# Where 128 parts of background matmul go: eight more behind the convolution, one less per step of the scan

## The chip, the cores and the metric

One core of a Trainium2 chip runs the whole program. The metric is the device time of one execution in microseconds (us), as the median of several. Engines are named as in the profile: PE (TensorE matmul), PEld (its weight loads), DVE (VectorE), ACT (ScalarE), POOL (GpSimd), SP (SyncE, which here only issues DMAs).

## The reference, cut to what matters

Two trunk layers run over 128 context tokens and 512 latent tokens (five blocks of 128). In each layer a mixing sublayer has four branches and a gate on each:

```
(a_u, a_v, b_val, b_gate, c_r, c_k, c_v, c_wd, c_ad, c_gd, d_q, d_k, d_v) = split_cols(h @ w_in)
o_a = gmlp_spatial_gate(gelu(a_u), gelu(a_v), ...)
o_b = conformer_conv(b_val, b_gate, ...)     # depthwise, 31 taps, then layernorm and silu
o_c = rwkv7_bidir(c_r, c_k, c_v, ...)        # a scan in both directions, then a norm over each head
o_d = attention(d_q, d_k, d_v, ...)
proj  = einsum('blnw,nwd->blnd', stack(o_a, o_b, o_c, o_d), w_branch)
gates = sigmoid(h @ w_gate + b_gate)         # 640 tokens x 1024 by 1024 x 4096
out   = einsum('blnd,blnd->bld', gates, proj) @ w_out
```

A mixture of experts follows. The gates need only h, so their matmuls can run at any time between the product with w_in and the projection.

## The kernel before

Each engine has its own instruction list, written by hand; the lists meet in semaphores. In a layer the order is: modulation, h, the product with w_in, the gMLP branch, the convolution, its layernorm ("LN"), attention over five blocks, the scan in five steps (`STEPS`), the norm behind the scan, then projection, w_out, router and experts.

**Parts.** The gate product is cut into 64 units (`UNITS`): unit i takes 128 gate columns and one half (320) of the tokens. Each unit is two parts, so `PARTS` holds 128 of them. A part is 12 matmuls of 320 columns: four tiles of the contraction, each as high x high, low x high and high x low in the split fp32r form. The first part of a unit also runs 16 small matmuls of the next modulation (`micro_rows`), and in odd units two more (`micro_columns`). `behind(lo, hi)` on PE runs the parts lo to hi in the place where it is called, so that PE has work while DVE and ACT do something that it waits for. ACT follows with `behind_out` (when a unit closes: a sigmoid into `stage`, a small copy; behind an even unit also `round_chunk`, which rounds the weights of the next chunk), DVE with `rests_behind` and POOL with `rest_of_chunk`. Two units share a chunk of weights; chunk q needs the low half of its split, `wg_lo = wg - wg_hi`. POOL makes it for the first `POOL_CHUNKS` chunks (L752), DVE for the others (L1704).

**Places.** Constants say how many parts stand behind what:

- `GMLP_PARTS` behind the wait for the gMLP norm (L971),
- `CONV_PARTS` between the transposes of the convolution's input and those of its output (L988). There DVE runs 62 operations over 655 columns (L1795, L1797), two for each tap, one after the other,
- `LN_PARTS` (L995), then `ATT_PARTS` for each block of attention,
- `STEP_PARTS` for each of the five steps of the scan,
- what is left of 128 behind the norm (L1195).

A place begins and ends at `closed(n)`: the next n at which a unit is complete. So whether a place starts at an even or an odd n moves parts between neighbours.

**A step of the scan** has these places for parts, in PE's order. `wa`: L1064, while DVE and ACT make the decays. `B`: L1075, while DVE makes the four scaled operands; then 16 transposes. `T`: L1082, while ACT and DVE copy the transposes. Then the small products `n_mm`, the gram matrices, and `N`: L1109. Then six levels of a triangular inverse (L1127), each a small product, a copy on ACT, a second product and a subtraction on DVE, with one part or two in each. Then the tail, without parts: products with the state, `u`, `sa` and the new state (L1162 to L1189), and DVE's sums (L1978 to L1996). The next step's `wa` products may run before DVE's sums are done.

DVE's `rests_behind` for the parts of `T` stands between the first form of the inverse (L1936) and the masks on the gram matrices (L1938 to L1942); PE's first level waits for the first of these masks. `rests_behind` for the parts of `B` stands ahead of the copies of the transposes (L1924).

Of the kernel before, what the change touches and what calls it, by code (L numbers as in the profile page):

```python
# [68 lines left out]
STEPS = [(0, 0), (1, 4), (2, 3), (3, 2), (4, 1)]  # L69


GMLP_PARTS, CONV_PARTS, LN_PARTS, ATT_PARTS, STEP_PARTS = 4, 26, 4, 5, 13
WA_PARTS = 2
LEVELS_FROM = 7
CONV_AT = GMLP_PARTS
# [2291 lines left out]
```

## Time and profile before

| | before |
|---|---|
| time, median of 3 runs | 2879.74 us (2872.77 to 2880.46) |
| the profiled execution's own time | 2854.98 us |
| its span, first to last instruction | 2853.4 us |
| busy: PE, PEld, DVE | 2353.5, 2001.2, 1413.5 us |
| busy: ACT, POOL | 1008.0, 248.5 us |
| mean granted TensorE clock | 0.889 of 2.4 GHz |

The granted clock is a share of 2.4 GHz: 1.00 is 2.4 GHz, 0.50 is 1.2 GHz, and a value between is a stretch with some of both. An engine's busy time counts its instructions alone, without its waits. Matmuls are pipelined, so starts are a better guide than durations of single ones.

### The profile page before, as it was taken

The numbers are of one execution on the slowest core, as the hardware profiler recorded it, in microseconds if no ns is written. First come the engines' busy times: TensorE is split into PE (matmuls) and PEld (weight loads), VectorE is DVE, ScalarE is ACT, GpSimd is POOL, SyncE is SP. The second block draws the span as 40 slices with busy tenths as digits, with TensorE's granted clock in tenths as the row PEclk, the third lists the DMA queues.
The fourth block names the chain that finished last, engine by engine and source line by source line (L and its number), as shares of the span: only waits on it lengthen the run. The fifth ranks groups of instructions, "written<-read, shape, count | busy, mean of one in ns | idle before, by whom it ended". The sixth has DMA issues, their size and how long they took to land.

```text
span 2853.4 us, 47907 instructions
## 1 busy us (share of the span) xinstructions
PE 2353.5 (82%) x19252; PEld 2001.2 (70%) x19252; DVE 1413.5 (50%) x1713; ACT 1008.0 (35%) x1448; POOL 248.5 (9%) x221
## 2 busy tenths in 40 slices
PE   4998689999997984999459896899999889669880
PEld 2787678888885673777248786888888847557770
DVE  2225724434345544888252285344443464548873
ACT  3113333222221123777231333332222201347772
POOL 0002111101110002000100121111100100100001
PEclk7998799988999987999769997999888989689995
DMA  7114232222324406999712242232322253179986
GB/s 313 59 59 142 85 88 91 90 79 83 104 89 193 173 30 239 396 397 396 290 71 89 93 141 62 88 92 94 93 81 73 71 227 134 70 293 396 393 339 250
DMA packets 102272, 467.04 MB, mean 164 GB/s; under 512 B 12160, under 2 KB 28800, under 8 KB 75008
## 3 DMA queue, kind: packets, MB, share of 16 engines
q1 hardware_dynamic: 81792, 352.36, 34.1%
q0 software_dynamic: 10320, 75.91, 7.3%
q10 hardware_dynamic: 9936, 35.66, 3.1%
q8 instruction: 156, 2.56, 0.4%
q14 instruction: 68, 0.56, 0.1%
HBM read 389.95 MB, written 94.90 MB: 170 GB/s over the span
## 4 chain that ended last, share of the span: by engine, by line
PE 57%; issue 19%; DVE 9%; ACT 6%; DMA 6%; POOL 3%; DVEq 0%; SPq 0%; ACTq 0%; POOLq 0%
PE ps L846 54%; ACT we_hi L1586 3%; PE ps L849 3%; DVE we_lo L2165 2%; POOL wg_lo L752 2%; DMA x_kept<-x 1%; DMA arena<-expert_out,slots 1%; POOL expert_rows L820 1%; DMA expert_out<-rows 1%; DVE arena L2195 1%; DMA rests_last<-hz_lo 1%; DMA arena<-expert_rows 0%; DVE wg_lo L1704 0%; DVE arena L2210 0%; DMA arena<-in_experts 0%
## 5 line engine op out<-in xcount | busy, mean ns | idle before, releaser
L846 PE MATMUL ps<-arena 64*64 64x64 f32 (+3 forms) x6608 | 423.3, 251 | 32.5 <-DMA arena<-in_wbranch 12.6
L846 PEld LDWEIGHTS ps<-arena 64*64 64x64 f32 (+2 forms) x6608 | 325.4, 146 | 131.3 <-issue 111.1
L2165 DVE TENSOR_TENSOR we_lo<-arena,we_hi 128x2048 fp32r<-128x2048 f32 x150 | 339.2, 2289 | 91.1 <-ACT we_hi L1586 91.1
L846 PE MATMUL ps<-hz_hi,wg_hi 128*128 128x320 f32 x1024 | 342.6, 335 | 24.7 <-DMA rests_last<-hz_lo 19.0
L846 PE MATMUL ps<-hz_hi,wg_lo 128*128 128x320 f32 x1024 | 324.0, 316 | 0.0
L1586 ACT CAST we_hi<-arena 128x2048 fp32r<-128x2048 f32 x150 | 282.1, 1911 | 0.9 <-DMA arena<-in_experts 0.7
L849 PE MATMUL ps<-fix,arena 128*128 128x128 f32 x836 | 134.7, 306 | 164.3 <-DMA arena<-expert_rows 65.7
L846 PE MATMUL ps<-rests,wg_hi 128*128 128x320 f32 x768 | 244.2, 318 | 0.0
L849 PEld LDWEIGHTS ps<-fix,arena 128*128 128x128 f32 x836 | 108.6, 157 | 189.0 <-DMA arena<-expert_rows 65.9
L846 PEld LDWEIGHTS ps<-hz_hi,wg_hi 128*128 128x128 f32 x1024 | 199.6, 195 | 39.7 <-issue 21.4
L846 PEld LDWEIGHTS ps<-hz_hi,wg_lo 128*128 128x128 f32 x1024 | 200.1, 195 | 0.0
L846 PE MATMUL ps<-wz_hi,hz_hi 128*128 128x512 f32 (+1 forms) x480 | 181.1, 377 | 17.3 <-DVE x L1680 17.3
L846 PE MATMUL ps<-wz_hi,hz_lo 128*128 128x512 f32 (+1 forms) x480 | 181.0, 377 | 0.0
L846 PE MATMUL ps<-w_lo,hz_hi 128*128 128x512 f32 (+1 forms) x480 | 179.9, 375 | 0.0
L846 PE MATMUL ps<-we_hi,te_hi 128*128 128x512 f32 x400 | 159.3, 398 | 8.8 <-DVE te_lo L2170 8.8
L846 PE MATMUL ps<-we_lo,te_hi 128*128 128x512 f32 x400 | 158.4, 396 | 0.0
L846 PE MATMUL ps<-we_hi,te_lo 128*128 128x512 f32 x400 | 158.3, 396 | 0.0
L846 PEld LDWEIGHTS ps<-rests,wg_hi 128*128 128x128 f32 x768 | 151.2, 197 | 0.0
L752 POOL TENSOR_TENSOR wg_lo<-ring,wg_hi 128x1024 fp32r<-128x1024 f32 x32 | 77.4, 2419 | 772.8 <-ACT wg_hi L1409 772.8
L1535 ACT COPY arena<-ps 128x512 f32<-128x512 f32 x60 | 35.2, 587 | 280.6 <-PE ps L846 280.6
L1797 DVE SCALAR_TENSOR_TENSOR x<-x,cols 128x655 f32<-128x655 f32 x120 | 132.1, 1142 | 2.1
L1696 DVE TENSOR_TENSOR w_lo<-ring,wz_hi 128x2048 fp32r<-128x2048 f32 x24 | 55.0, 2292 | 141.9 <-ACT wz_hi L1384 141.9
(304 smaller groups left out, 4075.0 us busy)
## 6 DMA issues: line engine op xcount, KB each, us to landing
arena<-in_experts SPq DMA_DIRECT2D x150, 1024.0 KB, 8.7
ring<-in_stream SPq DMA_DIRECT2D x26, 2048.0 KB, 9.3
ring<-in_gate_stream SPq DMA_DIRECT2D x64, 512.0 KB, 3.9
arena<-in_mod_stream SPq DMA_DIRECT2D x128, 256.0 KB, 3.0
expert_rows<-in_stream POOLq DMA_DIRECT2D x50, 512.0 KB, 4.2
arena<-expert_rows SPq DMA_DIRECT2D x50, 512.0 KB, 7.0
expert_out<-rows ACTq DMA_DIRECT2D x50, 512.0 KB, 8.2
gates<-arena SPq DMA_DIRECT2D x128, 160.0 KB, 3.0
```

Source lines behind the costliest of these rows:

```text
L752: nc.gpsimd.tensor_tensor(wg_lo[q % 2], wg[q % 2], wg_hi[q % 2].bitcast(F32), ALU.subtract).then_inc(pool_split, 1)
L820: pool.indirect_dma_start(rows_dram, to, hm[:, b, :], None).then_inc(rows_sent, 16)
L846: return nc.tensor.matmul(out, lhsT, rhs, start=start, stop=stop)
L849: return nc.tensor.transpose(out, in_, ident)
L1535: nc.scalar.copy(Xc.rearrange("p g t -> p (g t)"), bank(0)).then_inc(xm_done, 1)
L1586: nc.scalar.copy(we_hi[n % HIS], raw[n % RAW]).then_inc(piece_hi, 1)
L1696: V.tensor_tensor(half_in(w_lo, v), half_in(ring, v), wz_hi[v % 2].bitcast(F32), ALU.subtract).then_inc(wlo_done, 2)
L1797: ins = V.scalar_tensor_tensor(cacc[f], src, cw[:, f, t:t + 1], cacc[f], ALU.mult, ALU.add)
L2165: V.tensor_tensor(we_lo[n % RAW], raw[n % RAW], we_hi[n % HIS].bitcast(F32), ALU.subtract).then_inc(piece_split, 1)
L2195: V.tensor_tensor(te_hid[i % 2], te_silu[i % 2], ps[:, (i % 2) * 512 + FF:(i % 2) * 512 + 2 * FF], ALU.mult).then_inc(hid_done, 1)
```

## The change

```
-GMLP_PARTS, CONV_PARTS, LN_PARTS, ATT_PARTS, STEP_PARTS = 4, 26, 4, 5, 13
+GMLP_PARTS, CONV_PARTS, LN_PARTS, ATT_PARTS, STEP_PARTS = 4, 34, 4, 5, 12
```

All else follows from it. Worked out with `closed` and `level_parts`, for each layer:

| place | before | after |
|---|---|---|
| behind the convolution | parts 4 to 29 (units 2 to 14) | parts 4 to 37 (units 2 to 18) |
| LN, attention | 4, 26 | 4, 26, in the same places, four units later |
| steps 0 to 4 | 12, 14, 12, 14, 12 parts | 12 each |
| first unit of steps 0 to 4 | 30, 36, 43, 49, 56 | 34, 40, 46, 52, 58 |
| behind the norm | 4 parts | none |
| chunks split by POOL | 16 | 18 |

| step before | wa | B | T | N | levels 0 to 4 | level 5 |
|---|---|---|---|---|---|---|
| 0, 2 and 4 | 1 | 3 | 2 | 0 | 1 each | 1 |
| 1 and 3 | 2 | 4 | 0 | 1 | 1 each | 2 |

After the change all five steps have the first of these rows, and all of them start with an even unit, as steps 0 and 4 did before. Step 2 before has the same row, but starts with an odd unit: its two parts in T are unit 45, which is odd, while in steps 0 and 4 T holds an even unit, whose end brings the rounding of a chunk on ACT and its split on DVE.

## Rows read from the trace of the kernel before

**Rows 1.** The chain of work that ended last: shares of the span by engine

```profile
PE 57%; issue 19%; DVE 9%; ACT 6%; DMA 6%; POOL 3%; DVEq 0%; SPq 0%; ACTq 0%; POOLq 0%
```

**Rows 2.** Stretches of layer 0: us, busy PE, PEld, DVE, ACT, POOL; clock; DMA

```profile
256.00:310.00 54.00, 53.88 (x532) 51.12 (x532) 51.64 (x47) 15.95 (x41) 14.44 (x6) 0.99 0.53 158
310.00:326.00 16.00, 0.00 (x0) 0.00 (x0) 15.70 (x16) 2.81 (x4) 2.34 (x1) 0.64 0.05 17
...
605.28:625.30 20.02, 19.33 (x133) 18.32 (x134) 2.89 (x6) 2.49 (x4) 0.00 (x0) 0.57 0.03 9
...
866.50:883.22 16.72, 11.07 (x94) 9.99 (x94) 15.98 (x18) 3.11 (x8) 0.00 (x0) 0.94 0.25 88
```

**Rows 3.** Instructions in order of time around layer 0's convolution: start, us, engine, line

```profile
258.74 67.21 DVE L1797 SCALAR_TENSOR_TENSOR x<-x,cols 128x655 f32<-128x655 f32 x60
...
303.36 2.41 POOL L752 TENSOR_TENSOR wg_lo<-ring,wg_hi 128x1024 fp32r<-128x1024 f32 x1 [5.85 <-ACT wg_hi L1409]
311.60 2.34 POOL L752 TENSOR_TENSOR wg_lo<-ring,wg_hi 128x1024 fp32r<-128x1024 f32 x1 [5.84 <-ACT wg_hi L1409]
...
326.00 2.40 PE L849 MATMUL ps<-fix,x 128*128 128x128 f32 x10 [16.12 <-DVE x L1797]
```

**Rows 4.** The tap operation over both layers: shortest, median, longest in ns

```profile
L1797 DVE SCALAR_TENSOR_TENSOR x<-x,cols x120: 889/900/3094, 258.7 to 1724.8; 128x655 f32<-128x655 f32 x120
```

**Rows 5.** DVE's last operation of each step: five of layer 0, two of layer 1

```profile
538.03 0.62 DVE L1985 TENSOR_TENSOR scan_state_out<-scan_state_scaled,small 128x128 f32<-128x128 f32 x2
...
624.68 0.62 DVE L1985 TENSOR_TENSOR scan_state<-scan_state_scaled,small 128x128 f32<-128x128 f32 x2
...
704.41 0.62 DVE L1985 TENSOR_TENSOR scan_state<-scan_state_scaled,small 128x128 f32<-128x128 f32 x2
...
788.49 0.62 DVE L1985 TENSOR_TENSOR scan_state<-scan_state_scaled,small 128x128 f32<-128x128 f32 x2
...
865.88 0.62 DVE L1985 TENSOR_TENSOR scan_state<-scan_state_scaled,small 128x128 f32<-128x128 f32 x2
...
2024.48 0.62 DVE L1985 TENSOR_TENSOR scan_state<-scan_state_scaled,small 128x128 f32<-128x128 f32 x2
...
2104.43 0.62 DVE L1985 TENSOR_TENSOR scan_state<-scan_state_scaled,small 128x128 f32<-128x128 f32 x2
```

**Rows 6.** The chain in order of time, steps 1 to 4: start, us, what

```profile
544.13 11.15 PE ps L846 x98
...
575.55 12.44 PE ps L846 x240
...
605.28 11.98 PE ps L846 x80
...
630.29 8.72 PE ps L846 x68
...
656.82 12.74 PE ps L846 x242
...
684.43 12.57 PE ps L846 x80
...
739.04 12.75 PE ps L846 x242
...
769.10 11.97 PE ps L846 x80
...
794.10 8.84 PE ps L846 x70
...
813.38 2.22 DVE wg_lo L1704
...
825.54 12.44 PE ps L846 x240
...
853.16 7.80 PE ps L846 x80
```

**Rows 7.** PE in order of time, step 3: the first product behind wa

```profile
711.09 1.89 PE L846 MATMUL ps<-arena,scan_sums 128*128 128x256 f32 x8
```

## The prediction, made before the change was run

> **What bounds the kernel now.** I read the chain of work that ended last first. PE holds 57% of it, DVE 9%, ACT 6% [rows 1], so a part taken from PE can be worth its full time, but only where PE is what the others wait for. Hence the second view, stretches between events, one by one.
>
> Behind the convolution PE works without a break up to 310 and then has nothing for 16.0 us, while DVE is busy for 15.70 of them [rows 2]. PE's next work, ten transposes, waited 16.12 us for the taps [rows 3]. So here DVE is the bound, and the hole is room for parts. How many fit: POOL splits one chunk for every two units, at 303.36 and 311.60 [rows 3], 8.24 us for four parts, 2.06 us a part at 2.4 GHz. Eight parts are 16.5 us. They fill the hole to the last 0.4 us.
>
> Behind the norm it is the other way round: of 16.72 us DVE is busy for 15.98, PE for 11.07 [rows 2]. PE's four parts there cover nothing that anyone waits for. Taking them away gives 0. (If DVE's chain were not there they would be worth 4 x 2.06 = 8.2 us.)
>
> The scan is PE's, mostly. From the ends of the steps [rows 5], each start plus 0.62, steps 1 to 4 of layer 0 take 86.6, 79.7, 84.1 and 77.4 us; step 2 of layer 1 takes 80.0. I cut each at three starts of the chain: the first product behind wa, the first level, the tail [rows 6, 7].
>
> | us | wa | B, T, N | levels | tail |
> |---|---|---|---|---|
> | step 1 (14 parts) | 5.5 | 31.4 | 29.7 | 20.0 |
> | step 2 (12, starts odd) | 5.0 | 26.5 | 27.6 | 20.6 |
> | step 3 (14) | 6.1 | 28.0 | 30.1 | 20.0 |
> | step 4 (12, starts even) | 5.0 | 31.4 | 27.6 | 13.3 |
>
> For example step 4: 794.10 - 789.11, 825.54 - 794.10, 853.16 - 825.54, 866.50 - 853.16.
>
> **The change, part by part.** Its table says that every step becomes a step 4. So the column by column difference to the row of step 4 is the price, except in the tail, which has no parts and which the edit doesn't touch.
>
> *Levels.* Steps 1 and 3 lose one part of level 5: 27.6 - 29.7 = -2.1 and 27.6 - 30.1 = -2.4 us. This is the true gain of the change in the scan, one part's price each.
>
> *wa.* Steps 1 and 3 lose one part there too. PE waits in this place for DVE and ACT: step 1 with two parts takes 5.5, of which step 4 with one saves at most 0.5, and that is the copying of the state that only step 1 has. I take 0. Step 3, which came to it with a late PE, took 6.1: -1.1.
>
> *B, T, N.* Five parts stand in these three places in every step, before and after, but their order changes. In steps with an even unit in T, DVE splits a chunk (813.38, 2.22 us [rows 6]) between the inverse's first form and the mask for which PE's first level waits; queued behind it are the masks, and behind them all six levels. Step 2, with the split elsewhere, has 26.5 where step 4 has 31.4. So step 2 loses 4.9, step 3 loses 31.4 - 28.0 = 3.5, step 1 nothing. Part of this may be a stretch at 1.2 GHz that comes and goes, and no row here has this form without it. I bound it by the nearest group at that clock, the ten transposes: 2.40 us of work [rows 3], which would be 1.2 less at 2.4 GHz. So -1.2 a step is the lower bound, 0 the upper. I take -0.5 for each of steps 1 to 3, -1.5.
>
> *Steps 0 and 4, LN and attention.* The same parts in the same places, 0.
>
> *Convolution.* PE's 16.5 us lie in the hole. But POOL's splits come along: 9 instead of 7 of them while DVE does taps. A tap takes 900 ns, and up to 3094 ns [rows 4]; 60 taps take 67.21 us where 60 x 0.90 is 54.0, so the seven splits cost (67.2 - 54.0) / 7 = 1.9 us each, by the longest tap 3.09 - 0.90 = 2.2. I take 2.1. The eighth split starts at 311.60 + 8.24 = 319.8, surely among the taps: +2.1. The ninth starts at 328.1, and the taps then end at 326.0 + 2.1 = 328.1. It comes as they finish; I take 0, the other end is +2.1.
>
> The Trainium skill says on the page "SBUF — State Buffer", section "Who interferes with whom", that a DVE operation with two SBUF inputs and a GpSimd operation that reads SBUF exclude each other for the whole instruction. By that rule a blocked tap would wait for all 2.4 us of the split, +2.4 where I take +2.1; the trace, with 3.09 us for the longest tap, lies slightly below, and the rule speaks against this change as the row does.
>
> *Clock behind the convolution.* The ten transposes run at 1.2 GHz after the hole, 2.40 us [rows 3]. With a hole of 328.1 - 326.4 = 1.7 us they may run at 2.4 GHz, which halves them: 0 to -1.2. I take -0.5; what follows is DVE's chain.
>
> *DMAs.* A unit brings its loads and its store wherever it runs. SP's queue keeps its order; behind the convolution the pace stays one unit in 4.1 us, at which the DMAs were 0.53 busy [rows 2], so nothing is late. The last gates are stored during step 4 instead of the norm, which nobody waited for.
>
> **Sum per layer:** convolution +2.1, clock -0.5, step 1 -2.1, step 2 +4.9, step 3 -1.1 + 3.5 - 2.4 = 0.0, stretch at 1.2 GHz -1.5, norm 0: +2.9. Two layers: +5.8, say +6 us. Against the profiled execution's 2854.98 (span 2853.4 and 1.6 around it) that is 2861. The median of the runs stands 24.8 us above the profiled execution, so for a median I put the 6 us on 2879.74: **2886 us**. With all bounds low a layer is 2.1 - 1.2 - 2.1 + 4.9 - 1.1 + 3.5 - 2.4 - 3.6 = +0.1, with all high 4.2 - 2.1 + 4.9 + 0.0 + 1.1 = +8.1 (step 3's wa unchanged). This case reaches from 0 to +16 us, 2880 to 2896.
>
> **The rivals.**
>
> *The order costs nothing* (0.15). Step 2 keeps its 26.5 and step 3 its 28.0, because DVE's split hides. Then a layer is +2.1 - 0.5 - 2.1 - 1.1 - 2.4 = -4.0, together -8: 2872. For it: that is one split in a long chain. Against: 31.4 in step 4, the very form that all take.
>
> *Every part counts* (0.06). Eight parts leave the scan and the norm and PE is the bound: -8 x 2.06 x 2 = -33, +4 for the splits: 2851. Against: the norm's 15.98 of 16.72 us on DVE, and the wa column.
>
> *The clock in the tails.* Steps 1, 2 and 3 have tails of 20.0 to 20.6 us, step 4 one of 13.3, with the same instructions (x80 in 11.98 against 7.80 [rows 6]). In step 1's tail the granted clock is 0.57 [rows 2], mostly 1.2 GHz. What decides is not in the parts of the tail, for there are none; the waits of PE ahead of it may. *Fewer tails at 1.2 GHz* (0.10): as all steps now have the form of step 4, all tails might run at 2.4 GHz, -6.7 each; with three tails fewer 6 - 20 = -14, with all six -34: 2852. *More of them* (0.17), the rival on the other side: the tail of step 4 falls to 1.2 GHz. It decides from one tail on: 6 + 6.7 = +13, 2893; with step 4 in both layers +19, 2899.
>
> The Trainium skill, page "TensorE: Matmul & The Clock Gate", section "Terms", puts the loss at the time at the lower clock times one half. Step 1's tail has (1 - 0.57) / 0.5 x 20.02 = 17.2 us of it, an estimate of 8.6 us lost. The difference of the tails, 6.7, is less, and the row decides.
>
> **How the numbers follow.** No change of under 0.3% (8.6 us) can be told from none in this kernel. My case has 0.52: within 0.34, slower 0.18. Order costs nothing, 0.15: within 0.12, faster 0.03. Every part 0.06 faster. Fewer tails at 1.2 GHz 0.10 faster, more of them 0.17 slower. Faster 0.19, within 0.46, slower 0.35. The range 2866 to 2900 reaches to one or two changed tails on either side and leaves out about 0.06 for every part, 0.06 each for the far ends of fewer and of more tails at 1.2 GHz.
>
> **What would show it.** The wait of the ten transposes for the taps shrinks from 16.12 to about 2 us; the 60 taps take 69 us, or 71 if the ninth split falls among them. POOL makes 36 splits. Steps 1, 2 and 3 show about 31 us from wa to the first level and 27.6 us of levels, and a wg_lo split of DVE in the chain of each. The norm stays at 16.7 us. I am wrong in mechanism if step 2 stays at 80 us with a tail of 20, if the norm shortens by more than 1 us, or if the tails, not these columns, carry the difference.

## The result, and the profile after

| | before | after |
|---|---|---|
| median, 20 runs each, taken in turn | 2863.84 us (2829.89 to 2882.23) | 2880.84 us (2867.23 to 2898.64) |
| the profiled execution's own time | 2854.98 us | 2891.87 us |
| its span | 2853.4 us | 2890.3 us |
| mean granted TensorE clock of it | 0.889 | 0.874 |

After to before is 1.0094, 95% interval 1.0066 to 1.0121: slower, by more than the 0.3% that can be told. That ratio is one of means and leaves out seven of before's twenty executions, the longest; over all 20 and 20 the means differ by 19.4 us, 0.7%. My number for after was 2886 and the range 2866 to 2900 holds it, but 0.46 of my chance lay on "within 0.3%" and 0.35 on slower, and the difference is about three times the 6 us that I added up. The span shows at once that two things are in it: time, and clock.

Behind the convolution, which is what the change is about, the profile after answers to [rows 2] and [rows 3]. Stretches of after (us, busy PE, PEld, DVE, ACT, POOL; clock; DMA): the taps, the former hole, and the norm.

```profile
257.10:311.00 53.90, 53.90 (x537) 51.47 (x537) 53.07 (x48) 16.04 (x39) 14.88 (x6) 1.00 0.53 161
311.00:327.67 16.67, 14.80 (x139) 13.87 (x138) 16.37 (x15) 5.02 (x13) 4.97 (x3) 1.00 0.57 170
...
893.69:910.41 16.72, 4.35 (x12) 3.49 (x12) 15.98 (x18) 0.37 (x2) 0.00 (x0) 0.60 0.00 0
```

Instructions of after in order of time around layer 0's convolution:

```profile
258.31 69.31 DVE L1797 SCALAR_TENSOR_TENSOR x<-x,cols 128x655 f32<-128x655 f32 x60
...
319.26 2.41 POOL L752 TENSOR_TENSOR wg_lo<-ring,wg_hi 128x1024 fp32r<-128x1024 f32 x1 [5.85 <-ACT wg_hi L1409]
327.52 2.35 POOL L752 TENSOR_TENSOR wg_lo<-ring,wg_hi 128x1024 fp32r<-128x1024 f32 x1 [5.84 <-ACT wg_hi L1409]
...
327.67 1.32 PE L849 MATMUL ps<-fix,x 128*128 128x128 f32 x10 [1.88 <-DVE x L1797]
```

PE fills the hole (14.80 of 16.67 us) and waits 1.88 us where it waited 16.12. The taps take 69.31 us for 67.21: the eighth split of POOL falls among them, the ninth at 327.52 comes as they end. The norm takes the same 16.72 us with PE busy for 4.35 of them instead of 11.07.

The scan is where the time went. DVE's last operation of each step of layer 0 in after, which answers to [rows 5]:

```profile
550.17 0.62 DVE L1985 TENSOR_TENSOR scan_state_out<-scan_state_scaled,small 128x128 f32<-128x128 f32 x2
...
636.43 0.29 DVE L1985 TENSOR_TENSOR scan_state<-scan_state_scaled,small 128x128 f32<-128x128 f32 x1 [0.16 <-DVE scan_state L1985]
...
721.55 0.62 DVE L1985 TENSOR_TENSOR scan_state<-scan_state_scaled,small 128x128 f32<-128x128 f32 x2
...
806.99 0.62 DVE L1985 TENSOR_TENSOR scan_state<-scan_state_scaled,small 128x128 f32<-128x128 f32 x2
...
893.07 0.62 DVE L1985 TENSOR_TENSOR scan_state<-scan_state_scaled,small 128x128 f32<-128x128 f32 x2
```

Steps 1 to 4 take 85.9, 85.4, 85.4 and 86.1 us, where before had 86.6, 79.7, 84.1 and 77.4. The chain of after in order of time through step 2 (start, us, what) answers to the second step of [rows 6]:

```profile
641.72 8.84 PE ps L846 x70
650.56 1.75 PE ps L849 x16
652.30 4.09 PE ps L846 x40
...
656.98 0.60 ACT wg_hi L1409
...
657.92 0.59 ACT arena L1530
...
659.14 0.69 DVE arena L1930
...
661.00 2.22 DVE wg_lo L1704
663.22 1.21 DVE x L1730
...
664.66 8.73 PE ps L846 x126
...
673.44 12.44 PE ps L846 x240
...
701.05 12.97 PE ps L846 x80
```

The split of DVE (L1704) stands in the chain, as expected, and PE's first level follows the mask behind it at 664.66. The same step in stretches:

```profile
641.72:656.50 14.78, 14.78 (x138) 14.01 (x142) 9.82 (x19) 7.81 (x15) 0.00 (x0) 1.00 0.33 94
656.50:664.66 8.16, 5.85 (x88) 4.61 (x83) 6.09 (x6) 2.00 (x4) 4.04 (x4) 1.00 0.50 151
664.66:673.40 8.74, 8.73 (x126) 7.96 (x126) 2.71 (x3) 0.58 (x1) 1.77 (x2) 0.61 0.26 92
673.44:701.05 27.61, 26.53 (x518) 24.07 (x519) 10.32 (x15) 6.12 (x14) 3.57 (x4) 1.00 0.31 93
701.05:722.17 21.12, 20.43 (x133) 19.35 (x134) 1.76 (x5) 2.47 (x3) 0.00 (x0) 0.54 0.09 30
```

What I had not seen: PE is without work for 2.3 us of the stretch up to 664.66, and directly behind it the clock is 0.61. Step 2 of before has the same two pieces, the way to the first level and the first level itself:

```profile
630.29:651.25 20.96, 20.56 (x214) 18.57 (x214) 14.22 (x24) 9.16 (x18) 4.05 (x4) 1.00 0.42 125
651.25:656.82 5.57, 5.48 (x126) 5.02 (x125) 2.11 (x3) 0.59 (x1) 1.77 (x2) 1.00 0.81 235
```

After needs 22.94 and 8.78 us for them (641.72 to 664.66 to 673.44). So of the 5.2 us that this step lost, 2.0 lie ahead of the first level, where the split is, and 3.2 in the level behind it, at the lower clock.

One correction of words: the start that my prediction calls "the first level" (825.54 in step 4, here 673.44) is that of the second level's first product; the first level begins at 664.66. The cut is at the same instruction in every step and every kernel, so the differences stand. I keep it, and call the two stretches "up to the cut" and "levels" from here on; the first level lies ahead of the cut.

**All ten steps by column.** Each step is cut at the same three starts in every trace and summed over both layers; there are two more traces of before and one of after (below). "At 1.2 GHz" counts the time at the lower level; a long tail is one of over 18 us; step 0's wa stands in "all else", with everything outside the steps.

| us | wa | up to the cut (of it at 1.2 GHz) | levels | tails (long ones) | all else | span |
|---|---|---|---|---|---|---|
| before | 42.9 | 300.7 (47.8) | 285.3 | 175.6 (6) | 2049.0 | 2853.4 |
| before, 2nd | 41.8 | 305.8 (61.4) | 285.3 | 195.5 (8) | 2048.4 | 2876.8 |
| before, 3rd | 42.8 | 300.3 (47.8) | 285.2 | 176.5 (6) | 2056.9 | 2861.8 |
| after | 41.0 | 324.4 (88.0) | 276.2 | 188.0 (7) | 2060.7 | 2890.3 |
| after, 2nd | 41.0 | 318.8 (75.1) | 276.1 | 195.9 (8) | 2057.8 | 2889.6 |
| difference of the means | -1.5 | +19.3 | -9.1 | +9.4 | +7.8 | +25.9 |
| my sum | -2.2 | +13.8 | -9.0 | 0 | +3.2 | +5.8 |

### The profile page after: what moved, and what is told of

It is laid out like the page before. It is cut to its first block, busy times and chain, and to the rows that moved or that the text cites. A ratio compares the mean times of both kernels' runs of the same rounds, so it can differ in the third digit from the quotient of the medians.

```text
span 2890.3 us, 47899 instructions
## 1 busy us (share of the span) xinstructions
PE 2396.0 (83%) x19252; PEld 2037.2 (70%) x19252; DVE 1420.2 (49%) x1709; ACT 1001.7 (35%) x1444; POOL 253.6 (9%) x225
## 4 chain that ended last, share of the span: by engine, by line
PE 56%; issue 19%; DVE 9%; ACT 6%; DMA 5%; POOL 3%; DVEq 0%; SPq 0%; ACTq 0%; POOLq 0%
PE ps L846 54%; ACT we_hi L1586 3%; PE ps L849 3%; POOL wg_lo L752 2%; DVE we_lo L2165 2%; DMA x_kept<-x 1%; DMA arena<-expert_out,slots 1%; DMA expert_out<-rows 1%; POOL expert_rows L820 1%; DVE wg_lo L1704 1%; DVE arena L2195 1%; DMA rests_last<-hz_lo 1%; DMA arena<-expert_rows 0%; DVE x L1730 0%; DVE arena L2210 0%
## 5 line engine op out<-in xcount | busy, mean ns | idle before, releaser
L752 POOL TENSOR_TENSOR wg_lo<-ring,wg_hi 128x1024 fp32r<-128x1024 f32 x36 | 86.8, 2411 | 770.2 <-ACT wg_hi L1409 770.2
L1797 DVE SCALAR_TENSOR_TENSOR x<-x,cols 128x655 f32<-128x655 f32 x120 | 136.8, 1181 | 2.1
L1950 DVE TENSOR_TENSOR arena<-arena,ps 128x512 f32<-128x512 f32 x50 | 34.3, 687 | 190.1 <-PE ps L846 190.1
```

What stands on the lines that cost most here:

```text
L752: nc.gpsimd.tensor_tensor(wg_lo[q % 2], wg[q % 2], wg_hi[q % 2].bitcast(F32), ALU.subtract).then_inc(pool_split, 1)
L1797: ins = V.scalar_tensor_tensor(cacc[f], src, cw[:, f, t:t + 1], cacc[f], ALU.mult, ALU.add)
L1950: V.tensor_tensor(Tc, Tc, by_problem[2], ALU.subtract).then_inc(tc_done, 1)
```

## The experiments

Times are medians; each was run in turn with the kernel before, and a ratio is to that. For the executions I also worked out the time at 1.2 GHz, 2 x (1 - clock) x span. Over the executions of one kernel, 1 us more of it goes with 0.34 us more time; a fit with one such slope and one constant for each kernel leaves 3.8 us over 144 executions (three of over 3,500 us, far off their kernels, are left out). The constants, all read at the same 650 us, are what I call "at equal clock": after stands there at before + 5.8 us (95%: +-2.4). This takes out also the slow stretches that a kernel brings on itself, so it is a second view and not the verdict.

**1. The convolution's half alone.**

```
-GMLP_PARTS, CONV_PARTS, LN_PARTS, ATT_PARTS, STEP_PARTS = 4, 26, 4, 5, 13
+GMLP_PARTS, CONV_PARTS, LN_PARTS, ATT_PARTS, STEP_PARTS = 4, 30, 4, 5, 13
```

> The conv half alone: 30 parts behind the convolution where before has 26, STEP_PARTS stays 13, so the four parts come from the norm and the steps keep their numbers of parts (12, 14, 12, 14, 12), though they start two units later. My theory (only PE's parts where PE is waited for count): the hole behind the taps shrinks from 16 to about 8 us, the eighth POOL split costs 2.1 us among the taps, the norm stays 16.7 us, the steps keep 77 to 87 us each: +2 us a layer, +4 in all against before. Rival 'every part counts': four parts leave the norm at 2.06 us each, -8.2 a layer, -16 in all. Rival 'the ninth split is the whole loss of the change': no difference to before at all here. Whatever the tails of the steps do to the clock adds 6.7 us for each tail that changes its level.

2875.57 us (9 runs), ratio 1.0092 (1.0052 to 1.0131), where the expectation was +4. At equal clock it is before + 0.8 us (+-3.2). Its trace agrees with that second number: a span of 2858.1, 300.8 us up to the cut, 285.3 of levels, 8 long taps in each layer for 7, a wait of 10.05 us ahead of the transposes and the norm 16.7. So four parts of 2.06 us taken away behind the norm bring nothing, and "every part counts" is refuted. But the executions that were timed lost 17 us, nearly the ratio of the whole change and with the steps' order as before; the trace doesn't show where: it was this version's fastest run. A second trace was to catch it:

> The version with 30 parts behind the convolution and 13 per step once more, since its first trace was its fastest execution (2859.68) while its median was 2875.57. If what this version loses over my columns lies in the stretches at 1.2 GHz, this trace has the same columns at equal clock, about 2861 + 0.34 x (us at 1.2 GHz - 650), and where it is near the median 7 or more tails at 1.2 GHz where the first trace had 5. If the loss is somewhere else, the clock's sum stays at 660 and another stretch is longer by 15 us.

2862.53 us, 646.6 us at 1.2 GHz and five long tails (the first trace has four; the expectation says five). It is again a fast one. The columns of the steps are those of before, but "all else" is 2064.6 and 2060.9 us in the two traces, where before has 2048.4 to 2056.9. Why the timed runs had more time at 1.2 GHz (702 us on average, before 647) stays open, and with it how much of the change's own 17 us comes from this half.

**2. The change with two parts less behind the convolution**, so that every step starts with an odd unit.

```
-GMLP_PARTS, CONV_PARTS, LN_PARTS, ATT_PARTS, STEP_PARTS = 4, 34, 4, 5, 12
+GMLP_PARTS, CONV_PARTS, LN_PARTS, ATT_PARTS, STEP_PARTS = 4, 32, 4, 5, 12
```

> The change with 32 instead of 34 parts behind the convolution: the steps have 12 parts each as in the change, two parts run behind the norm, and every step starts one unit earlier, with an odd unit. So the unit in T is odd and DVE's split of a chunk stands ahead of the transposes' copies and not between the inverse's first form and the masks. My theory: wa to the first level takes 26.5 us in all ten steps (31.7 after the change), so -5 a step, about -50 against the changed kernel and, with the same number of slow tails as before, 27.6 of levels in each and one or two splits more among the taps, about -25 to -35 against before. Rival 'the order costs nothing': 31.5 in all steps as after the change, 0 against it. Rival 'the clock decides': the sum of us at 1.2 GHz follows the tails, and the gain here is 6.7 times the difference in slow tails whatever the columns do.

2827.8 us, ratio 0.9908 (0.9872 to 0.9944): faster than both. The chain through its step 3, the answer to step 2 of after above:

```profile
708.03 8.72 PE ps L846 x68
716.76 1.75 PE ps L849 x16
718.50 5.33 PE ps L846 x106
...
723.86 0.59 ACT arena L1530
...
725.08 0.69 DVE arena L1930
...
725.80 1.23 DVE arena L1936
...
727.08 7.40 PE ps L846 x132
...
734.51 2.51 PE ps L846 x40
```

From wa to the cut it is 26.47 us for 31.72, with no split in the chain and the first level right behind the inverse. The column sums to 272.7 us in place of 321.6 and the tails, seven long ones, to 187.8 in place of 192.0. The medians differ by 53 us, the traces by 71 (this one is the version's fastest execution): 49 of them sit in this column, where the order of DVE's work was to put them, 4 in the tails and 18 outside the steps, in "all else", which I had not expected. "The order costs nothing" is refuted, and so is "the clock decides".

Not every step has 26.5: three of the ten have 3 to 7 us at 1.2 GHz there. Step 3 and step 2 in this trace, without and with:

```profile
708.04:734.51 26.47, 26.04 (x338) 23.58 (x339) 16.32 (x26) 9.72 (x19) 5.83 (x6) 1.00 0.50 149
624.64:654.29 29.65, 29.22 (x338) 26.33 (x339) 16.33 (x26) 9.72 (x19) 5.81 (x6) 0.88 0.43 133
```

The same instructions, and 3.2 us more at a clock of 0.88. That is the price of such a stretch in this place, which I had bounded at 1.2.

**3. Only the place of DVE's split.** In the changed kernel:

```
-rests_behind(closed(part + 5), closed(part + 6))
 dve.wait_ge(gram_mm, now.next("gram_mm"))
 masked_gram(gb, 0, 0).then_inc(gram_done, 1)
 masked_gram(gb, 1024, 1).then_inc(gram_done, 1)
 dve.wait_ge(gram_mm, now.next("gram_mm"))
 masked_gram(gk, 2048, 0).then_inc(gram_done, 1)
+rests_behind(closed(part + 5), closed(part + 6))
```

> The changed kernel with one line moved on DVE: the rests_behind for the parts of T comes behind the last mask of the first gram matrix and no longer ahead of it, so that the 2.22 us split isn't between the inverse's first form and the mask for which PE's first level waits. My theory: wa to the first level falls from 31.7 by at least the split's own 2.2 and at most to the 26.5 of step 2 before, -2.2 to -4.9 in each of ten steps, -22 to -49 us against the changed kernel. Rival 'the order costs nothing': within 3 us of the changed kernel, the column stays at 31.5. Rival 'the clock': the column falls but tails now at 2.4 GHz fall to 1.2 (or the other way), 6.7 us each, and the total goes with their number.

2856.04 us, ratio 1.0004 (0.998 to 1.0027): one line takes 25 us off the changed kernel and brings it level with before. The column up to the cut is 296.0 us for 321.6; levels and wa are as in after, the tails 181.3 us with six long ones. Step 2 of this version, and in it the first level, for which after needed 8.78 us:

```profile
629.35:656.52 27.17, 26.35 (x340) 23.90 (x341) 18.68 (x27) 10.40 (x19) 5.83 (x6) 1.00 0.43 125
650.69:656.52 5.83, 5.79 (x127) 5.31 (x127) 4.37 (x4) 0.59 (x1) 1.78 (x2) 1.00 0.74 225
```

31.72 against 27.17: 2.9 of the 4.5 us are the first level, 8.78 us at a clock of 0.61 and 5.83 at 1.00, and 1.6 are the way to it, 22.94 for 21.34, somewhat less than the split's own 2.2. Four of the ten steps have it so; the other six still have 6.8 to 13.7 us at 1.2 GHz and take 30.1 to 33.6 us. In four of those, steps 0 and 4 of both layers, the slow stretch is still the first level (8.7 us), with no split ahead of it. So the split isn't the only thing that the clock falls behind. At a clock of 1.00 the column is 0.7 us above the 26.5 of experiment 2; ACT's rounding, 0.60 us ahead of the copy (L1409 in after's chain above), still stands there.

**4. The other way round for single steps.**

```
-GMLP_PARTS, CONV_PARTS, LN_PARTS, ATT_PARTS, STEP_PARTS = 4, 26, 4, 5, 13
+GMLP_PARTS, CONV_PARTS, LN_PARTS, ATT_PARTS, STEP_PARTS = 4, 28, 4, 5, 13
```

> 28 parts behind the convolution, STEP_PARTS 13: one unit more than before there, two parts left for the norm, and the scan's first unit is odd. Units of steps move by one, so steps 0 and 4 have the odd unit in T and step 2 the even one. My theory: steps 0 and 4 lose 4.9 us each from wa to the first level (31.5 to 26.5), step 2 gains 4.9 (26.5 to 31.5), steps 1 and 3 stay; no extra or one extra split among the taps (0 to +2.1): -3 to -5 a layer, -6 to -10 in all against before. Rival 'the order costs nothing': 0 to +4. Rival 'the clock': whatever tails change, 6.7 us each.

2850.81 us, ratio 0.9967 (0.993 to 1.0004), at equal clock before - 6.7 (+-2.6). Up to the cut, steps 0 and 4 have 26.5 us in both layers, step 2 31.6 and 34.3. The time of these three steps goes with the parity of the unit in T, in both directions. Steps 1 and 3, which were to stay, didn't: step 1 fell from 31.4 to 28.0 us and step 3 rose from 28.0 to 29.6 and 31.3, for their first units changed parity too.

**5. No unit in T at all**: 33 parts behind the convolution, which rounds the places so that every step has 2, 4, 0, 1 parts, one in levels 0 to 4 and none in level 5.

```
-GMLP_PARTS, CONV_PARTS, LN_PARTS, ATT_PARTS, STEP_PARTS = 4, 34, 4, 5, 12
+GMLP_PARTS, CONV_PARTS, LN_PARTS, ATT_PARTS, STEP_PARTS = 4, 33, 4, 5, 12
```

> 33 parts behind the convolution, STEP_PARTS 12: places round to whole units so that every step has the form with 2 parts in wa, 4 in B, none in T, 1 in N, one in levels 0 to 4 and none in level 5; two parts are left for the norm. No split of DVE stands between the inverse's first form and the masks. My theory: wa to the first level takes 28.0 us where the clock stays (as step 3 before) and 31.4 where a slow stretch falls in, the levels 25.5 to 27.6, wa 5.0 to 6.1. Against the changed kernel -2.4 to -5.8 a step, -24 to -58 us; so near the version with 32 parts (-55). Rival 'order costs nothing': -2.1 a step or less from level 5 alone, -20 us. Rival 'the clock decides': us at 1.2 GHz near 700 and no gain beyond that.

2855.94 us, ratio 1.0004 (0.9974 to 1.0034). The columns came as expected (28.0 up to the cut in every step, levels 26.5 to 27.5), but all ten tails are long, 20.3 to 22.7 us. Levels and tail of step 2:

```profile
657.88:685.33 27.45, 24.65 (x507) 22.36 (x507) 11.46 (x16) 5.34 (x11) 4.39 (x4) 1.00 0.31 98
685.33:707.84 22.51, 21.82 (x133) 20.69 (x134) 1.76 (x5) 2.47 (x3) 0.00 (x0) 0.50 0.00 1
```

The tails sum to 217.7 us, 26 more than in after. "The clock decides" holds in part: -25 us against after, at the low end of the -24 to -58 that I expected; the column up to the cut gave 42 us, and the tails took 26 back. Level 5 without a part leaves PE idle for 2.8 us of 27.45 (1.1 in after's step 2).

**6. A part in the tail.** The last part of each step goes from the levels to just ahead of PE's wait for u:

```
-behind(*level_parts(part, lev))
+if lev < INNER:
+    behind(*level_parts(part, lev))
...
+behind(*level_parts(part, INNER))
```

> The changed kernel with each step's last part (that of level 5) moved on PE from the levels into the tail, to just ahead of the wait for u; ACT's sigmoid of it moves along, behind the copies of u. The work is the same. Theory 'PE's gaps ahead of and in the tail lower the clock': with 2.06 us of dense matmuls in the tail the tails stay at 2.4 GHz, the levels take 25.5 to 27.6 and the tail 13.3 to 15.4 in place of 20.8; with seven slow tails fewer that is up to -47 us against the changed kernel, and us at 1.2 GHz fall from about 700 to about 580. Rival 'the tail is slow by what ran up to it, not by its own gaps': the same number of slow tails, 0 to +2.1 a step (the part at half clock costs 4.1), 0 to +20 us. Rival 'the part is only hidden': -2.1 in levels, +0 in tail where PE waits for u anyway, -20 us at unchanged clock.

2905.68 us, ratio 1.0153 (1.0112 to 1.0193). Step 2's levels and tail:

```profile
672.78:699.27 26.49, 24.65 (x506) 22.34 (x507) 10.32 (x15) 5.34 (x11) 3.55 (x4) 1.00 0.30 94
699.27:718.58 19.31, 18.62 (x146) 17.92 (x147) 1.17 (x3) 3.26 (x6) 0.00 (x0) 0.73 0.13 36
```

The levels give back only 1.1 us a step, the tail still begins at 1.2 GHz and comes back to full clock only in its second half, and all ten tails take 19.3 to 21.0 us. Both hopes fell: the tail isn't kept at 2.4 GHz by work put inside it, and the part isn't hidden there. The other columns rose as well, up to the cut to 330.3 us and wa from 41.0 to 46.4. The same in the version of experiment 2:

> The same move of the last part into the tail in the version with 32 parts behind the convolution, whose tails were slow in 7 of 10 steps in its profiled execution. If the gaps in the tail lower the clock: up to -47 us against that version. If not: 0 to +20 us, with 7 or so slow tails. If the part fills PE's wait at the level-5 end: -20 us at the same clock.

2840.0 us, 12 more than without the move, ten long tails.

**7. The best version once more**, with the line of experiment 3 moved too, which has nothing to do there.

> The version with 32 parts with the one line of DVE moved behind the masks as well. Here T holds an odd unit, so rests_behind has no split to do there; the steps' instructions are the same as without the move. So 0 against the version with 32 parts: within 5 us of it, and any difference shows what two builds of the same lists differ by. If instead the move itself gains (the rival: the earlier gain came from something else than the split), 5 to 15 us faster.

2819.57 us, ratio 0.9869 (0.9832 to 0.9905), and at equal clock 1.3 us from experiment 2. The same work in the same order is 8 us apart in the median, by the clock (616 us at 1.2 GHz on average against 593); in the traces its column up to the cut has 3.4 us at 1.2 GHz, experiment 2's 16.8.

**8. Whose are the long tails?** Further traces of the same kernels.

> The kernel before once more, for a second trace of the same lists. Theory 'the tails' clock isn't set by the lists but by how the run falls against the throttle': the stretches from wa to the first level and the levels repeat to 0.2 us where their clock is the same, but other tails than steps 1, 2 and 3 of layer 0 and 1, 2, 3 of layer 1 are at 1.2 GHz, or another number of them, and the time moves with the us at 1.2 GHz by about 0.35 us for each. Rival 'the lists decide': the same six tails at 1.2 GHz and a time within 3 us of 2855.

> A third trace of the kernel before, as before_again: between 4 and 8 slow tails if the run decides, the same six if the lists do. Time 2860 + 0.34 x (us at 1.2 GHz - 650) within 8 us.

> The changed kernel once more, for a second trace. Theory 'the run decides': other tails at 1.2 GHz than the seven of the first trace (all of layer 0, steps 0 and 1 of layer 1), with the rest of each step as it was, and a time of 2866 + 0.34 x (us at 1.2 GHz - 650) within 8 us. Rival 'the lists decide': the same seven, and 2892 within 3 us.

2878.4, 2863.41 and 2891.16 us. Before has six, eight and six long tails, after seven and eight. In before's second trace step 1 of layer 0 is short and step 4 long, the reverse of the first:

```profile
615.10:629.64 14.54, 13.85 (x135) 13.06 (x136) 2.89 (x6) 2.49 (x4) 0.00 (x0) 0.88 0.04 12
861.89:882.65 20.76, 18.30 (x128) 17.50 (x128) 1.66 (x5) 2.47 (x3) 0.00 (x0) 0.55 0.03 9
```

So one list can have either, and in before the run decides, not the list. In after's second trace, steps 3 and 4:

```profile
786.62:807.90 21.28, 20.59 (x132) 19.53 (x133) 1.67 (x5) 2.46 (x3) 0.00 (x0) 0.54 0.09 31
872.40:885.73 13.33, 10.87 (x128) 10.32 (x128) 1.66 (x5) 2.46 (x3) 0.00 (x0) 1.00 0.56 210
```

After's two traces agree nearly everywhere else (its time, 2891.16, fits both the theory's formula, 2893, and the rival's 2892; its tails changed in three of ten places, which speaks against the rival). Before's second trace also settles step 2: with a slow stretch it takes 29.75 us up to the cut, 26.53 without.

```profile
634.64:664.39 29.75, 29.27 (x338) 26.42 (x339) 16.34 (x26) 9.74 (x19) 5.84 (x6) 0.89 0.43 131
```

| version | parts behind the norm | median, us | against before at equal clock | up to the cut | long tails | all else |
|---|---|---|---|---|---|---|
| after | 0 | 2880.84 | +5.8 | 324.4, 318.8 | 7, 8 | 2060.7, 2057.8 |
| conv 30, step 13 | 0 | 2875.57 | +0.8 | 300.8, 302.1 | 4, 5 | 2064.6, 2060.9 |
| conv 28, step 13 | 2 | 2850.81 | -6.7 | 288.6 | 8 | 2041.6 |
| after, split behind the masks | 0 | 2856.04 | -9.6 | 296.0 | 6 | 2058.0 |
| conv 33, step 12 | 2 | 2855.94 | -7.1 | 279.9 | 10 | 2041.3 |
| **conv 32, step 12** | 2 | 2827.8, 2819.57 | -21.5, -22.8 | 272.7, 266.5 | 7, 6 | 2041.3, 2043.5 |
| after, part in the tail | 0 | 2905.68 | +21.7 | 330.3 | 10 | 2060.7 |
| conv 32, part in the tail | 2 | 2840.0 | -11.3 | 271.3 | 10 | 2041.6 |

The last column falls into two groups: 2041 to 2044 us in the versions that keep two parts behind the norm, 2058 to 2065 in those that keep none (before, with four, 2048.4 to 2056.9). The first trace of after and that of experiment 2 differ by 4 us a layer between the last tap and the scan, and by 5 us a layer from w_out's first sum to the router's. That second stretch in layer 0, after and then experiment 2:

```profile
1024.47:1095.10 70.63, 64.03 (x289) 56.37 (x288) 30.82 (x34) 16.64 (x19) 0.00 (x0) 0.81 0.08 30
...
989.29:1054.73 65.44, 57.76 (x289) 50.11 (x288) 30.81 (x34) 17.92 (x20) 0.00 (x0) 0.88 0.09 33
```

The same products, at 0.81 and at 0.88. No experiment took this apart, so why isn't shown; it is 18 of the 71 us by which the trace of experiment 2 is ahead of after's.

## Why the prediction was right, and where it wasn't

**Convolution, +2.1 a layer.** Right. PE's eight parts lie in the hole. The taps took 69.31 for 67.21 us in layer 0, and over both layers a tap takes 1181 ns on average for 1142, 4.7 us over 120 taps, 2.3 for each added split. The Trainium skill's rule on the page "SBUF — State Buffer", section "Who interferes with whom", by which such a tap waits for the whole split, gives 2.4 with the 2.41 us of the trace; the two layers together agree with it, and my 2.1 was a little low.

**Clock behind the convolution, -0.5.** The ten transposes do halve, 1.32 us for 2.40, in three of the four layers traced; in layer 1 of the first trace they take 2.36. But what follows is hardly shorter: from the taps' end to the first scores of attention it is 25.9, 27.0, 25.9 and 25.9 us for 26.0 to 26.4. The gain is about 0. Further on, between there and the scan, where I had 0 for attention, after is longer: 142.3 to 142.9 us from the last tap to the scan for 140.0, once 141.7. That is 2.2 a layer, as much as the taps, and "all else" grew by 7.8 us where I had 3.2.

**Norm, 0.** Right for the norm itself, 16.72 us in both and 16.7 in experiment 1. Whether the stretches behind it pay for PE's lack of work there (clock 0.60 for 0.94) is open, as said under the last table.

**Levels, -2.1 and -2.4.** Right: -9.1 over both layers, -9.0 in the sum. wa: -1.5 for -2.2.

**Order of DVE's split, +4.9 and +3.5.** The place is right and the price too, +5.2 in step 2 and +3.8 in step 3 of layer 0: it is what the steps pay for the change. Experiment 3 shows it by moving only the split: the median goes from 2880.84 to 2856.04. Experiments 2 and 4 show it by the parity of the unit in T. But I read the 4.9 as waits on DVE with at most 1.2 of clock in it. Of the 5.2 in step 2, waits ahead of the first level are 2.0 and the first level at the lower clock is 3.2.

**The stretch at 1.2 GHz, -1.5 a layer.** This term failed, in size and sign. I took it for something that comes and goes, worth 1.2 us at most. It costs 2.9 to 3.2 us (8.78 us against 5.83 and 5.57 in the first level; 29.65 against 26.47 where it falls into B), and in the form with the split in T it doesn't go: all ten steps of after have it, in both traces. Up to the cut, after has 75 to 88 us at 1.2 GHz and before 48 to 61. The column grew by 19.3 us and not by 13.8: 3.0 of the difference is this saving that never came, and 2.3 are steps 0 and 4, which I had at 0. There step 0 grew by 0.6 and 1.0 us in the means; step 4 moved by -0.6 and +1.2, which is within what it does from trace to trace of before (31.3 to 34.4).

**The tails, 0.** +9.4 in the traces. My rival "more of them" named the mechanism, one or two more long tails at 6.7 us each. But before itself varies between six and eight and after between seven and eight, so from three and two traces nobody can tell that the change has more of them. What is measured is that after's runs have 700 us at 1.2 GHz on average and before's 647. At 0.34 us each that is 18 us. Of the 64 us by which the traces differ in it, 29 are up to the cut, and there experiment 3, with the split moved, has 53.0 us again, as before has. That the rest belongs to the change and not to the run isn't shown.

So the forecast time was right and its likeliest story, within 0.3%, was not. That 2886 came within 5 us of 2880.84 is luck: I put 6 us on a median of three runs, 2879.74, and before's twenty runs have 2863.84, so a base 16 us too high stood against a difference 11 us too small. The 6 us were a sum at unchanged clock, and at equal clock +5.8 is what the fit gives; that they agree so well is luck too, since my sum had a wrong saving of 3 us in it and left the tails out. The rival "every part counts" fell by experiment 1, "the order costs nothing" by 2 and 3, "fewer tails at 1.2 GHz" by the traces. The price of a tail, 6.7 us, was low for some: 21.28 against 13.33 us here is 7.9. By the Trainium skill, page "TensorE: Matmul & The Clock Gate", section "Terms", half the time at the lower clock is lost, 0.92 x 21.28 / 2 = 9.8 us, an estimate; in the tails, where PE also waits, the measured loss is again less.

## What to carry to other kernels

Background work fills a hole well, but check where the boundary that you move leaves the other engines' share of it: here a step with the same twelve parts takes 26.5 or 31.7 us up to the cut, by whether an even unit, with its 2.2 us split on DVE, falls between two links of the chain. Count for every place what each engine does for the part, put it behind the chain's own instruction, and choose the size by where the helpers land: 32 parts beat 34 and 26. Where single executions of one kernel differ by up to 1.8%, as before's twenty do (2829.89 to 2882.23 us), compare column sums of several traces, leave no column out, and price a hole on PE at the hole plus what the clock takes behind it: here 2.0 and 3.2 us.

## What the runs showed of the hardware that I had not expected

- In after PE was without work for 2.3 of 8.16 us in the middle of dense work, and the next 8.7 us had a clock of 0.61 (664.66 to 673.40). In step 2 of experiment 3 it lacked work for 0.8 us over 21.3 us, and the same products ran at 1.00 in 5.83 us (650.69 to 656.52).
- The tail of a step has the same instructions at 0.54 in one step and at 1.00 in the next (21.28 and 13.33 us), and the same step of the same kernel changes between runs.
- Dense matmuls inside the tail don't prevent its slow start; PE's shorter work ahead of it (level 5 without its part) went with ten long tails of ten in three versions.
- Over the executions of a kernel, 1 us more at 1.2 GHz goes with 0.34 us more time. PE's work alone loses more: the ten transposes took 2.40 us at 1.2 GHz and 1.32 at 2.4.
